# Value tiles and queries of heads 2 and 3 in alternating order, with a ring of split chunks that skips two places

### Which function is being tuned?

```python
qa, ka, va, fa, qb, kb, vb, ga, gb = jnp.split(h @ w_in, offs, axis=-1)
...
s = jnp.einsum('bqhd,bkhd->bhqk', q_i, k).astype(jnp.float32)
s = s + (c_i[..., :, None] - c_t[:, :, None, :])
s = jnp.where(k_pos[None, :] <= q_pos[:, None], s, NEG_INF)
p = jax.nn.softmax(s, axis=-1)
return jnp.einsum('bhqk,bkhd->bqhd', p.astype(v.dtype), v)
```

### What does the change do?

Before, the products between the turns were, in head 2: query 4, query 5, value tile 4, value tile 5; in head 3: value tile 6, value tile 7, query 6, query 7 (queries are counted over both attentions; 4 to 9 are those of the dilated one). After it they are, in head 2: query 4, value tile 4, value tile 5, query 5; in head 3: value tile 6, query 6, value tile 7, query 7. Steps, products and bytes are the same in number. Since the two value chunks are held until value tile 7, the place that would be query 6's turn in the ring is not free before it; the ring skips two places at that chunk, so that it takes the place of query 5, and query 7's chunk and the later ones follow from there.

```diff
     fill[0], fill[1] = ka(2)[1:] + qa(2), ka(3)[1:] + qa(3)
-    fill[2], fill[3] = qb[0:2] + va(1)[4:6], va(1)[6:] + qb[2:4]
+    fill[2] = qb[0:1] + va(1)[4:6] + qb[1:2]
+    fill[3] = va(1)[6:7] + qb[2:3] + va(1)[7:] + qb[3:4]
     fill[4], fill[5] = b0[:3] + qb[4:5], b0[3:] + qb[5:] + v3[:2]
...
                 if what == CHUNK_NO["in", COL_QA]:
                     at += 2
+                if what == CHUNK_NO["in", COL_QB + 2 * P]:
+                    at += 4
                 halves, at = [at % (2 * RING), (at + 1) % (2 * RING)], at + 2
```

### Where does the old version spend its time?

One profiled execution on the slowest core, in us unless ns is written; L12 is line 12 of the kernel. 1 busy time (PEld: TensorE's weight loads), 2 busy tenths in 40 slices (PEclk: granted clock), 3 DMA queues, 4 the chain that ended last, 5 costly groups with the idle time before them and its releaser, 6 DMA issues. The chain is left out here.

```text
span 1313.6 us, 17501 instructions; the slowest of 8 cores (1295.4 to 1313.6 us)
## 1 busy us (share of the span) xinstructions
PE 1236.7 (94%) x6574; PEld 1058.4 (81%) x6574; DVE 816.2 (62%) x1271; ACT 530.2 (40%) x940; POOL 310.5 (24%) x322
## 2 busy tenths in 40 slices
PE   2999999999999999999999999989999879979997
PEld 1778888888888888888887888778888768879997
DVE  5676646565656556555558886555343654678994
ACT  3533543131322223231345655444332322566773
POOL 4601224133232313131410001000040350223420
PEclk9899999999999999999999999899999856589999
DMA  7221113121212212121162333222151680756982
GB/s 219 68 84 49 32 44 90 40 70 41 67 53 75 73 53 80 60 60 45 34 225 79 96 75 99 90 85 87 33 162 60 161 214 16 259 179 215 302 271 81
DMA packets 42592, 135.46 MB, mean 103 GB/s; under 512 B 7793, under 2 KB 11578, under 8 KB 41388
## 3 DMA queue, kind: packets, MB, share of 16 engines
q1 hardware_dynamic: 31072, 110.90, 27.0%
q10 hardware_dynamic: 5964, 11.58, 3.3%
q0 software_dynamic: 5472, 11.85, 3.1%
HBM read 131.92 MB, written 5.91 MB: 105 GB/s over the span
## 5 line engine op out<-in xcount | busy, mean ns | idle before, releaser
L799 DVE TENSOR_TENSOR w_lo<-w_raw,w_hi 128x1024 fp32r<-128x1024 f32 (+2 forms) x243 | 265.4, 1105 | 100.1 <-ACT w_hi L791 98.6
L791 ACT ACTIVATE w_hi<-w_raw 128x1024 fp32r<-128x1024 f32 (+2 forms) x243 | 214.2, 898 | 110.6 <-PE ps L874 67.1
L872 PE MATMUL ps<-h,w_hi 128*128 128x512 f32 (+3 forms) x464 | 181.1, 390 | 2.5 <-DVE acc L2404 2.5
L873 PE MATMUL ps<-h,w_hi 128*128 128x512 f32 (+3 forms) x464 | 179.2, 386 | 0.0
L874 PE MATMUL ps<-h,w_lo 128*128 128x512 f32 (+3 forms) x464 | 179.2, 386 | 0.0
L2404 DVE TENSOR_TENSOR acc<-acc,ps 128x512 f32<-128x512 f32 x128 | 86.4, 685 | 52.2 <-PE ps L874 51.6
L905 PE MATMUL ps<-block,w_hi 128*128 128x512 f32 x288 | 112.2, 390 | 0.2 <-DVE product_sums L1029 0.2
L907 PE MATMUL ps<-block,w_lo 128*128 128x512 f32 x288 | 112.1, 389 | 0.0
L906 PE MATMUL ps<-block,w_hi 128*128 128x512 f32 x288 | 112.0, 389 | 0.0
L799 DVE TENSOR_TENSOR w_lo<-factor_sums,w_hi 128x512 fp32r<-128x512 f32 x72 | 49.7, 690 | 97.9 <-ACT w_hi L791 94.2
L791 ACT ACTIVATE w_hi<-factor_sums 128x512 fp32r<-128x512 f32 x72 | 45.1, 627 | 157.2 <-PE ps L874 68.8
(11 more groups left out here) (374 smaller groups left out, 2749.1 us busy)
## 6 DMA issues: line engine op xcount, KB each, us to landing
w_raw<-w_chunks SPq DMA_DIRECT2D x203, 512.0 KB, 4.4
x_again<-x_t ACTq DMA_DIRECT2D x4, 1024.0 KB, 6.5
x_quarter<-x_t ACTq DMA_DIRECT2D x3, 1024.0 KB, 16.0
w_raw<-w_chunks SPq DMA_DIRECT2D x8, 384.0 KB, 5.9
buf_b<-cache_b POOLq DMA_DIRECT2D x4, 512.0 KB, 3.9
h_scaled<-bias_rows POOLq DMA_DIRECT2D x14, 128.0 KB, 3.6
cache_rows<-cache_b ACTq DMA_DIRECT2D x4, 384.0 KB, 9.1
x_quarter<-x_t SPq DMA_DIRECT2D x1, 1024.0 KB, 15.6
```

Source lines behind the costliest of these rows:

```text
L791: last = act.activation(dst(hi_of), src, ACT.Copy)
L799: last = dve.tensor_tensor(dst(lo_of), src, dst(hi_of).bitcast(F32), ALU.subtract)
L872: pe.matmul(out, hi, r_hi, start=(first and n == 0), stop=False, skip_group_check=not (first and end))
L873: pe.matmul(out, hi, r_lo, start=False, stop=False, skip_group_check=not (first and end))
```

### What were the times without the change?

| what | before |
|---|---|
| median of 3 runs | 1311.97 us (1310.66 to 1313.29) |
| the profiled execution | 1315.38 us |
| its span on the slowest core (core 6) | 1313.6 us |
| spans of all cores | 1295.4 to 1313.6 us |
| PE busy | 1236.7 us, 94% |
| DVE busy | 816.2 us, 62% |
| ACT busy | 530.2 us, 40% |
| mean granted TensorE clock, core 6 | 0.943 |

### What did the forecast say?

TensorE was taken to set the pace in heads 2 and 3, as long as its weight chunk is split. Head 2's -1.1 us and head 3's +3.1 us, with clock falls, made about +3 us: 1315.0 us, range 1310.5 to 1318.5.

### What happened to the run time?

New time over old: 1.0042, so close to no change.

The kernel after the change is slower: 1315.94 us, median of 20 runs, against 1312.09 us before, also of 20. The ratio of after to before is 1.0042, 95% interval 1.003 to 1.0054, or about 5.5 us, where the two medians lie 3.9 us apart. (Both sets hold a few executions above 1360 us in which the cores of a die showed a lower clock; the ratio leaves them out.) The profiled execution took 1316.12 us, with spans of the cores from 1302.6 to 1314.2 us; their mean rose from 1303.4 to 1309.2 us.

What follows compares the result with a forecast made beforehand.

Steps and rivals of the forecast that it cites:

- Head 2 gains 1.1 us: Head 2, first value tile: its second chunk is split earlier, so TensorE waits 2.1 us instead of 3.19 us.
- The wait that stays: Head 2, first value tile: TensorE still waits 2.1 us for the second chunk, until 856.4 us in the timeline.
- Query 6 waits 1.9 us: Head 3, third query: its chunk's split is queued behind the softmax and first turn, about 1.9 us, as in head 2.
- Query 7 waits 2.9 us: Head 3, last query: its chunk's split starts only when the last value product has ended; TensorE waits 2.9 us.
- The wait of 0.6 us for a turned block: Head 3: a later 0.6 us, set with the 1.05 us wait against the new waits; head 3 loses 3.1 us.
- The clock: none to two falls of 1.7 us each: Clock falls added to the +2.0 us sum: none to two more of 1.7 us, likely part of one; total about +3 us.
- the row that the 1.7 us came from: Head 2 before the change: after the 3.19 us wait the clock averages 0.57 over 3.95 us, about 1.7 us more.
- Nothing later gives it back: Work after heads 2 and 3: no later part of the kernel recovers the loss of about 3 us.
- The strongest way to the other side named in the prediction: Heads 2 and 3: head 2 gains 2.7 us, head 3 loses only 1 us, 1310.3 us; chance of faster 0.14.

### Why was the prediction right, with the clock's share too small?

Head n stands here for the stretch of TensorE's work from the scores ahead of head n's turns to the next scores; value tiles and queries are the products of the input projection run in it.

The main cause of the 5.5 us (1.0042): in head 3 the weight chunk of the last query (query 7) is split into a place of the ring that the last value tile still reads, and after the change that query comes right behind the tile. The place was the same before, but there query 6's product stood between, and TensorE waited 1.05 us. Now it waits 2.95 us, and the clock falls from 2.4 to 1.2 GHz for about 10 us behind that and the new 1.74 us wait before query 6. With one more skip in the ring, so that query 7's chunk gets a place that is free earlier and TensorE's order stays as it is, the wait was 0.18 us, and the kernel took 0.9981 times the time before instead of 1.0042 times.

Point by point, each step of the prediction with what was measured:

- Slower, 1315.0 us, range 1310.5 to 1318.5 us. Right: 1315.94 us. The forecast difference was 3 us, and by the ratio about 5.5 us were measured (3.9 us between the medians). That the level came within 1 us is in part luck.
- Head 2 gains 1.1 us, since the value tile comes right behind the first query and its second chunk is split earlier. Measured 0.9 us on the mean of the cores (20.40 to 19.50 us); three other kernels with this order in head 2 took 18.87 to 19.10 us there, one more with the old order 20.01 us, each in one execution. The wait that stays was forecast at 2.1 us; it was 3.06 us, against 4.32 us before, on cores that came there at full clock. The row it was taken from was of a core whose clock was low in the first query, so both waits were shorter there.
- Query 6 waits 1.9 us, since it comes before its split has got through the softmax and the first turn. Right: 1.74 us on all cores. The 1.9 us was an estimate by likeness with head 2, not worked out from a row of its own.
- Query 7 waits 2.9 us, since its place is free only behind the last value tile. Right: 2.95 us on all cores. The wait of 0.6 us for a turned block behind it vanished, as forecast.
- The clock: none to two falls of 1.7 us each, about 1 us in the sum. This is the term that was mis-sized: one fall came on seven of eight cores and two on the other, and the one behind query 7's wait lasted about 10 us, where the row that the 1.7 us came from had a fall of 3.4 us (0.57 over 3.95 us). With the two waits filled by matmuls, and so the clock held at 1.00, heads 3 and 4 together took 35.88 us instead of 40.21 us: the falls cost 4.3 us. Most of it lay in head 4 (19.84 instead of 16.70 us), in which the change touches nothing; the prediction took the price of a fall from the 3.95 us behind the wait in head 2, and did not follow the low clock beyond head 3.
- Left out of the prediction: head 4 loses its own wait of 0.7 us for a turned block (16.70 us with the waits of head 3 filled and full clock, 17.30 us before). Why it goes was not followed up. The sum then closes: head 2 -0.9 us, waits of head 3 +3.05 us (19.18 against 16.13 us), head 4's wait -0.6 us, the clock +4.3 us, together 5.9 us.
- "Nothing later gives it back": right; the sum over heads 2 to 4 grew by 5.9 us and the mean span of the cores by 5.9 us, in one execution of each kernel, so the match to the tenth is chance.

The strongest way to the other side named in the prediction, a quick split for the last query and a clock that holds, did not occur in the changed kernel, but describes well the kernel with the other place: heads 2 to 4 took 53.05 us there, 0.8 us less than before. So alternating values and queries need not cost; it costs where a query's chunk gets a place that the value tile right ahead of it reads last. The clock did hold there in head 4 on all cores, and in head 3 on six of eight. Alternation in head 2 alone, without a skip, moved the same wait to query 6 (3.38 us), and alternation in head 3 alone, also without a skip, had it at query 7 (2.95 us).

That waiting for data brings TensorE's clock down, and that the next work then starts slow, is also what the Trainium skill says, in "TensorE: Matmul & The Clock Gate", section "HAM oscillation — how this bites in real kernels". On the first point the traces agree: granted clock 0.80 in head 4 of the slowest core with the waits, 1.00 on all cores with them filled. On the second they differ: on that core the next query's matmuls ran at full clock for about 1.3 us behind the wait before the clock fell.

### What carries over to other kernels?

When work is reordered around a ring of buffers, write down for each moved item which buffer it gets, who reads that last, and what stands between that reader and the item: a value tile that holds its chunk for long must not hand its place to the very next product. Count a wait of TensorE twice, once for itself and once for the clock behind it, and look for the second part in the stage that follows, which the change may not touch at all. And to tell a clock loss from a wait, fill the wait with work that is thrown away: what comes back is the clock's part.

### What did the runs show of the hardware?

The falls of the clock behind these waits differed in length, and the wait ahead did not decide it. Behind one wait of 3.38 us (order changed in head 2 alone) the clock of six cores averaged 0.91 over 19.15 us, which is 3.4 us at 1.2 GHz (twice 0.09 times 19.15); on the other two it was 0.83 over 20.1 us, which is 6.8 us. Behind one wait of 2.95 us (order changed in head 3 alone), in one execution, core 5 was slow for 3.4 us, core 1 for about 10.3 us (twice 0.04 times 17.76 and twice 0.22 times 20.24), and core 0 for about 13.7 us (0.85 over 19.20 us and 0.80 over 19.89 us). In the changed kernel, with 1.74 and 2.95 us, all eight cores had a fall of about 10.2 us. Mostly the clock fell while matmuls were running again, on core 5 of the changed kernel 1.3 us behind the end of the wait; on the cores with 6.8 and 13.7 us it fell during the wait. What decides the length was not tried. With query 7's wait removed, the 1.74 us wait alone brought the clock down on two cores of eight.

The Trainium skill ("TensorE: Matmul & The Clock Gate", section "Terms") puts the penalty at the slow time times one half. By the granted clock that is 3.9 us in head 4 of the changed kernel, mean of the cores; the comparison with filled waits gives 3.1 us (19.84 to 16.70 us), so the measurement decides for the smaller price. That some of head 4's work does not scale with the clock would explain it, but was not measured by itself.
